# Split weight tiles with the columns of a block's two halves interwoven in SBUF

**Profiler page.** How to read it: one execution, slowest core, us unless ns; L and a number is a source line. 1 busy time by engine, 2 the same in 40 slices (tenths; PEclk the granted TensorE clock), 3 DMA queues, 4 the chain that set the end, 5 groups by cost and what they waited for, 6 DMA issues and landing times.

```text
span 2186.0 us, 43155 instructions
## 1 busy us (share of the span) xinstructions
PE 2160.0 (99%) x17793; PEld 2138.9 (98%) x17793; DVE 1226.8 (56%) x1329; ACT 992.0 (45%) x1239; POOL 202.0 (9%) x154
## 2 busy tenths in 40 slices
PE   7999999999999999999999999999999999999998
PEld 7999999999999999999999999999999999999998
DVE  6566756654554555455575675575455545545553
ACT  5545544543443344344454564454344334434443
POOL 3002211000000000011213201200000000001112
PEclk9999999999999999999999999999999999999999
DMA  7754454656565755565545555556565556565651
GB/s 222 229 191 129 153 182 142 192 176 189 177 190 175 226 176 188 175 186 179 181 146 177 172 173 173 173 159 188 175 189 176 189 176 187 177 186 179 185 180 59
DMA packets 380643, 386.91 MB, mean 177 GB/s; under 512 B 6804, under 2 KB 378316, under 8 KB 380430
## 3 DMA queue, kind: packets, MB, share of 16 engines
q1 hardware_dynamic: 374530, 380.02, 56.2%
q10 hardware_dynamic: 6036, 5.80, 0.8%
HBM read 380.10 MB, written 5.71 MB: 176 GB/s over the span
## 4 chain that ended last, share of the span: by engine, by line
PE 93%; DVE 5%; ACT 1%; DMA 0%; issue 0%; POOL 0%; SPq 0%; DVEq 0%; ACTq 0%; POOLq 0%
PE ps L1462 30%; PE ps L1464 30%; PE ps L1463 30%; DVE hlo L1045 1%; DVE wlo L1020 1%; DVE wlo L1012 1%; DVE x L1074 1%; DVE y L1069 0%; PE ps L1840 0%; PE ps L1680 0%; PE ps L1769 0%; PE ps L1666 0%; DMA region<-in_x_prompt_dram 0%; DVE region L1445 0%; ACT hhi L640 0%
## 5 line engine op out<-in xcount | busy, mean ns | idle before, releaser
L1012 DVE TENSOR_TENSOR wlo<-raw,whi 128x1024 fp32r<-128x1024 f32 x688 | 865.2, 1261 | 760.7 <-ACT whi L602 760.1
L602 ACT ACTIVATE whi<-raw 128x1024 fp32r<-128x1024 f32 x688 | 727.5, 1059 | 1016.9 <-PE ps L1464 1012.7
L1462 PE MATMUL ps<-hhi,whi 128*128 128x264 f32 x2944 | 842.5, 286 | 5.1 <-DVE hlo L1045 3.3
L1463 PE MATMUL ps<-hlo,whi 128*128 128x264 f32 x2944 | 835.1, 284 | 0.0
L1464 PE MATMUL ps<-hhi,wlo 128*128 128x264 f32 x2944 | 835.0, 284 | 0.0
L1462 PE MATMUL ps<-ahi,whi 128*128 128x264 f32 x2560 | 726.6, 284 | 0.0
L1464 PE MATMUL ps<-ahi,wlo 128*128 128x264 f32 x2560 | 724.5, 283 | 0.0
L1463 PE MATMUL ps<-alo,whi 128*128 128x264 f32 x2560 | 724.5, 283 | 0.0
L1462 PEld LDWEIGHTS ps<-hhi,whi 128*128 128x128 f32 x2944 | 555.3, 189 | 11.8 <-issue 6.5
L1464 PEld LDWEIGHTS ps<-hhi,wlo 128*128 128x128 f32 x2944 | 555.4, 189 | 0.0
L1463 PEld LDWEIGHTS ps<-hlo,whi 128*128 128x128 f32 x2944 | 555.1, 189 | 0.1
(11 more groups left out here) (219 smaller groups left out, 998.7 us busy)
## 6 DMA issues: line engine op xcount, KB each, us to landing
raw<-in_w_ffn_up_dram SPq DMA_DIRECT2D x128, 1024.0 KB, 5.6
raw<-in_w_ffn_down_dram SPq DMA_DIRECT2D x128, 1024.0 KB, 5.3
raw<-in_w_in_even_dram SPq DMA_DIRECT2D x36, 1024.0 KB, 5.1
raw<-in_w_in_cmlp_dram SPq DMA_DIRECT2D x32, 1024.0 KB, 5.4
raw<-in_w_out_even_dram SPq DMA_DIRECT2D x16, 1024.0 KB, 5.3
raw<-in_w_out_cmlp_dram SPq DMA_DIRECT2D x16, 1024.0 KB, 5.3
region<-in_x_prompt_dram SPq DMA_DIRECT2D x4, 512.0 KB, 8.3
out_y_prompt_dram<-region SPq DMA_DIRECT2D x8, 256.0 KB
```

Source lines behind the costliest of these rows:

```text
L602: act.activation(whi[:, QK * q:QK * q + QK, :], raw[:, 2 * par + q // 2, k, :], ACT.Copy).then_inc(w_hi_ready, 1)
L1012: dve.tensor_tensor(wlo[:, QK * q:QK * q + QK, :], raw[:, 2 * par + q // 2, k, :], whi[:, QK * q:QK * q + QK, :].bitcast(F32), ALU.subtrac ...
L1462: pe.matmul(out, whi[:, k, cols], hi[:, k, ::-1], start=(k == 0), stop=False)
L1463: pe.matmul(out, whi[:, k, cols], lo[:, k, ::-1], start=False, stop=False)
```

**Starting point.**

- time, median of three: 2188.71 us
- span of the profiled execution (the three runs: 2188.09, 2188.9 and 2188.71 us): 2186.0 us
- TensorE matmul, busy: 2160.0 us (99%), x17793
- TensorE weight load, busy: 2138.9 us (98%), x17793
- VectorE, busy: 1226.8 us (56%)
- ScalarE, busy: 992.0 us (45%)
- GpSimd, busy: 202.0 us (9%)
- share of the chain that ended last: TensorE 93%, VectorE 5%, ScalarE 1%
- DMA: 386.91 MB, mean 177 GB/s

**Reference program.**

```python
def ffn(h, w_up, w_down):                    # w_up (2048, 8192), w_down (8192, 2048)
    a = jax.nn.relu(h @ w_up)
    return (a * a) @ w_down

def even_prompt(h, w_in, w_out, conv_w, sinks):
    q, k, v, gate_b, gate_c, h_conv = split_even(h @ w_in)      # w_in (2048, 4608)
    ...                                      # rotary, windowed attention with sinks, short convolution
    out = jnp.concatenate([attn, conv], axis=-1) @ w_out        # w_out (2048, 2048)

def cmlp_prompt(h, w_in, w_out, ln_g, ln_b, w_s, b_s):
    u, v = cmlp_uv(h, w_in, ln_g, ln_b)      # gelu(h @ w_in), w_in (2048, 4096)
    ...                                      # causal mixing of positions, times u
    return gated.reshape(b, s, CMLP_W) @ w_out, v[:, s - CHUNK:]

def reference(...):
    for i in range(DEPTH):                   # DEPTH = 2: an even layer, then an odd one
        ...                                  # mixer
        xp = xp + rmsnorm(ffn(rmsnorm(xp, g_ffn_pre[i]), w_ffn_up[i], w_ffn_down[i]), g_ffn_post[i])
        xs = xs + rmsnorm(ffn(rmsnorm(xs, g_ffn_pre[i]), w_ffn_up[i], w_ffn_down[i]), g_ffn_post[i])
```

**Change tried.** The splits of ScalarE and VectorE write the same values to other places. Column `c` of half `j` of a row, which lay at word `128 j + c`, now lies at word `2 c + j`. Both engines read `raw` in the order of before, one half after the other, and write `whi` and `wlo` with a step of two words; VectorE also reads `whi` with that step. TensorE takes the weights of half `j` as every second word from word `j` on. Loads into `raw`, all semaphores, the number of instructions and the moving operands stay.

```diff
--- before.py
+++ after.py
@@ -96,6 +96,12 @@
         raw = sb("raw", [P, 4, 2 * QK, BC])
         whi = sb("whi", [P, CH, WROW], F32R)[:, :, 0:BC]
         wlo = sb("wlo", [P, CH, WROW], F32R)[:, :, 0:BC]
+
+        def woven(w):
+            return w.rearrange("p k (c j) -> p k j c", j=2)
+
+        def halves(w):
+            return w.rearrange("p k (j c) -> p k j c", j=2)
         x = sb("x", [P, CH, T])
         y = sb("y", [P, CH, T])
         hhi = sb("hhi", [P, CH, T], F32R)
@@ -599,7 +605,7 @@
 
                     act.wait_ge(w_used, 8 * P2 + 4 * par - 4 + q + 1)
                 k = slice(QK * (q % 2), QK * (q % 2) + QK)
-                act.activation(whi[:, QK * q:QK * q + QK, :], raw[:, 2 * par + q // 2, k, :], ACT.Copy
+                act.activation(woven(whi[:, QK * q:QK * q + QK, :]), halves(raw[:, 2 * par + q // 2, k, :]), ACT.Copy
                                ).then_inc(w_hi_ready, 1)
 
             def next_hi(P2, par, qs=range(NQ)):
@@ -614,7 +620,7 @@
                     act.wait_ge(raw_loaded[2 * par + q // 2], 16 * P2 + 16)
                 act.wait_ge(w_used, 8 * P2 + t - 3)
                 k = slice(QK * (q % 2), QK * (q % 2) + QK)
-                act.activation(whi[:, QK * slot:QK * slot + QK, :], raw[:, 2 * par + q // 2, k, :], ACT.Copy
+                act.activation(woven(whi[:, QK * slot:QK * slot + QK, :]), halves(raw[:, 2 * par + q // 2, k, :]), ACT.Copy
                                ).then_inc(w_hi_ready, 1)
 
             def square_y(n, par, k, i):
@@ -1009,16 +1015,16 @@
 
                 dve.wait_ge(w_hi_ready, 8 * P2 + 4 * par + q + 1)
                 k = slice(QK * (q % 2), QK * (q % 2) + QK)
-                dve.tensor_tensor(wlo[:, QK * q:QK * q + QK, :], raw[:, 2 * par + q // 2, k, :],
-                                  whi[:, QK * q:QK * q + QK, :].bitcast(F32), ALU.subtract).then_inc(w_lo_ready, 1)
+                dve.tensor_tensor(woven(wlo[:, QK * q:QK * q + QK, :]), halves(raw[:, 2 * par + q // 2, k, :]),
+                                  woven(whi[:, QK * q:QK * q + QK, :].bitcast(F32)), ALU.subtract).then_inc(w_lo_ready, 1)
 
             def wave_lo(P2, t):
 
                 par, q, slot = wave_task(t)
                 dve.wait_ge(w_hi_ready, 8 * P2 + t + 1)
                 k = slice(QK * (q % 2), QK * (q % 2) + QK)
-                dve.tensor_tensor(wlo[:, QK * slot:QK * slot + QK, :], raw[:, 2 * par + q // 2, k, :],
-                                  whi[:, QK * slot:QK * slot + QK, :].bitcast(F32), ALU.subtract).then_inc(w_lo_ready, 1)
+                dve.tensor_tensor(woven(wlo[:, QK * slot:QK * slot + QK, :]), halves(raw[:, 2 * par + q // 2, k, :]),
+                                  woven(whi[:, QK * slot:QK * slot + QK, :].bitcast(F32)), ALU.subtract).then_inc(w_lo_ready, 1)
 
             def next_lo(P2, par, qs):
                 for q in qs:
@@ -1457,7 +1463,7 @@
                     if operand:
                         operand(k)
                     for j in range(2):
-                        cols = slice(P * j, P * j + P)
+                        cols = slice(j, BC, 2)
                         out = ps[:, 2 * par + j, 0:T][:, ::-1]
                         pe.matmul(out, whi[:, k, cols], hi[:, k, ::-1], start=(k == 0), stop=False)
                         pe.matmul(out, whi[:, k, cols], lo[:, k, ::-1], start=False, stop=False)
```

**Predicted.** TensorE was taken as the bound: 17,088 matmuls at 0.12 us make 2,051 us of the 2,188.7. With that spacing unchanged the forecast was 2,189 us, range 2,120 to 2,240, with 0.42 for within 0.2%.

**Effect.** New time over old: 1.025, so slower.

The changed kernel takes 2243.18 us, the median of four runs (2242.26 to 2244.44), against 2188.4 us for the kernel before. The ratio is 1.025, with a 95% interval of 1.0238 to 1.0263: 54.8 us slower.

A forecast was written before the change was run, and what follows sets the result against it.

The forecast's parts named there:

- the argument from evenness: TensorE's matmul starts: equal spacing for whi and wlo loads and both halves speaks for a fixed cost; unchanged 0.12 us, 2,189 us.
- The mechanism given for slower: TensorE's weight load: with a stride it is longer and becomes the limit, 4 ns a start, 68 us, 2,257 us; slower 0.28.
- The mechanism given for faster: Weight and column reads meeting in SBUF: new stride takes away up to half of 10 ns, 86 us, 2,103 us; faster 0.30.
- the 24 cycles above the 264 columns: Each matmul start: 288 cycles for 264 columns, so some 24 cycles, 10 ns, belong to something else; together 171 us.
- TensorE alone sets the time where the change acts: TensorE busy 100.00 of 100 us from 600 to 700 us, with no idle time between a weight tile's three products.
- any nanosecond a start is 17 us: Over 17,088 matmuls, 1 ns a matmul is 17 us, 0.8%, so any stride effect on the load shows.
- ScalarE's and VectorE's part: Strided splits, 4.24 and 5.04 us a block against TensorE's 11.5; even a tenth more hides, but for a few us.

**Why the prediction was wrong.**

It forecast no change, 2,189 us in a range of 2,120 to 2,240, with a chance of 0.28 for slower; the kernel took 2243.2 us, 2.5% slower.

**The cause.** TensorE starts a matmul every 123.5 ns in the steady stretches instead of every 120.1, because the weight reads at a step of two words and the column reads of the matmul in flight fall at a bad distance in SBUF. Moving the activations, with the tiles declared behind them, 64 bytes further from the weights brought the changed kernel to 2188.14 us, level with the kernel before. The same 64 bytes made the kernel before 2240.99 us, nearly as slow as the changed one. With TensorE's reads changed alone the kernel took 2242.4 us, with the splits changed alone 2188.34.

**The step that failed** was the argument from evenness, by which the prediction put the change of the distance from start to start at nothing, where 3.3 ns were measured. The prediction read the same 0.12 us for loads of the high and low weights and for both halves as a sign of "a fixed cost that no address moves". In the kernel before the cost does look fixed: a load that reads one single word left all distances as they were, and the time at 2188.51 us. But that the present addresses cost nothing doesn't mean that others cost nothing too. The kernel before was even because all its row tiles (the 16 slices of 128 channels over which a product is summed) have the same distance, a multiple of 256 bytes, between weight row and activation row, and with words side by side that distance is a good one. With weight rows of 256 instead of 264 words, so that the distance runs through eight values 32 bytes apart, the same kernel shows 123.0 ns at 64 bytes more and 120.1 at none.

**The mechanism given for slower** was also not the one. It priced a load that is itself longer with a step, at 4 ns a start, 2,257 us. The size is near the 3.3 ns measured, but by luck: a step of two takes 120.1 to 120.4 ns at seven of the eight distances tried, and with the 64 bytes between weights and activations the changed kernel ran at the fast time though its loads stayed at 195 ns, against 189 before. Only at a step of four words is the load the limit: 234 ns a start, 4119.9 us.

**The mechanism given for faster** was that meetings of the two reads made up the 24 cycles above the 264 columns, and that the stride might remove half. It named the right pair of readers with the wrong sign. No layout tried took anything off the kernel before; the change brought the meetings in.

**What was right.** TensorE alone sets the time where the change acts, and any nanosecond a start is 17 us: 54.8 us are 3.2 ns times 17,088, against 3.3 ns in the steady stretches. ScalarE's and VectorE's part hid, as forecast: the split went from 1,059 to 1,191 ns a quarter on ScalarE and stayed at 1,261 on VectorE, and the kernel with the splits alone lost nothing. The 17 us a nanosecond should have made the range wider upwards: the measured time lies 3 us above it.

**What stays open.** The runs show which distances are bad for two steps with columns read from the last to the first, not the rule behind them: how the two reads are served, why the kernel before with 64 bytes more has two paces in one execution (122.4 ns from 403 to 1132 us, 123.5 ns from 1475 to 2115 us), and why the pattern with forward columns repeats every four row tiles, though there too the distance between the rows is constant. Four row tiles are 4,224 bytes, 33 times 128, so an effect of absolute places would fit there; it was not tried. That the loss comes from the two reads meeting is read from this dependence; no record shows a stalled read. That absolute places are to blame is ruled out for backward columns in the two kernels compared: from row tile to row tile both rows move on by 1,056 bytes, 32 more than a multiple of 256, and all sixteen row tiles show the same pattern.

No version that computes the whole product beat the kernel before: the best layout of the interwoven weights only drew level, and even loads of a single word stayed at 120.1 ns.

**What to carry to other kernels.**

Where TensorE streams without a gap, count its starts per 100 us before and after: 64 unused bytes in a layout can cost 2.5% (2187.76 to 2240.99 us) with TensorE 100% busy in both profiles. Keep the distance between a stationary tile's row and the row of the moving tile constant over the loop, then try a few offsets of 32 bytes; a run in which the two row lengths differ by 32 bytes tries eight at once, if the trace is read row tile by row tile. An even cadence doesn't show that addresses don't matter; here it only meant that every row tile had the same good distance.

**What the runs showed of the hardware.**

- The time from one matmul's start to the next depends on the distance in SBUF between the weights being loaded and the columns being streamed, with a period of 256 bytes in the runs with rows of 256 words: 120.1 to 123.0 ns for words side by side, 120.1 to 123.2 for every second word. The Trainium skill, "SBUF — State Buffer", section "Who interferes with whom", lists TensorE's two reads, moving operand and weights, as independent; these runs measured otherwise: 64 bytes of distance alone cost 53 us in 2,188.
- At a bad distance one kernel ran at two paces within one execution, 122.4 ns a start from 403 to 1132 us and 123.5 ns from 1475 to 2115 us, with the same instructions and tiles; no change of pace fell inside an unbroken stream of matmuls.
- The direction matters too: the kernel before took 27.1 us more with forward columns (2215.23 against 2188.1 us), which no wait in the profile shows.
- A weight load with one word in 16 bytes used takes 0.33 us and sets a pace of 234 ns; with two words used it takes 195 ns and keeps up with 120 ns.
- ScalarE's copy to every second word takes 1,178 to 1,191 ns where side by side it takes 1,059 (1,154 in the run with forward columns); VectorE's subtraction with the same step stays at 1,261 ns.
